# Hybrid decoder layer on 8 cores: each step of the mixer takes its own tile's logarithm, scan and exponentials; key and query products move to the end of VectorE's step

## The chip, the cores and the metric

The kernel runs on the 8 cores of one Trainium2 chip. Each core executes the same program on its own share of the data: one prompt of the batch (2,048 tokens) and 16 of the 128 sample sequences (8 tokens each). The metric is the device time in microseconds of the slowest core. Most of its work is done by five engines with a queue each: TensorE (PE, and PEld for its weight loads), VectorE (DVE), ScalarE (ACT), GpSimd (POOL) and SyncE (SP, which here only starts transfers). An engine runs its own instructions in the order in which they are written, and waits for the others by semaphores.

## The reference

One decoder layer, the same weights for prompts and samples, width 1,024:

```
h    = rmsnorm(x) ; proj = h @ w_in          # 8 column blocks of 512: rq rk rv rg hq hf hi hg
A (retention, 4 heads of 128):  q, k rotary; fixed decay gamma_h per head; v = rv
B (HGRN2, 4 heads of 128):      f = lb + (1 - lb) sigmoid(hf); log_f = log(f); k = 1 - f
                                q = silu(hq) / sqrt(128); v = hi
chunkwise for both:  b = cumsum(log g);  o = (q k^T * decay) v + (q exp(b)) S
                     S = S exp(b_last) + (k exp(b_last - b))^T v
o    = head_rmsnorm(o) * silu(gate) ; x = x + concat(o_A, o_B) @ w_out
x    = x + square(relu(rmsnorm(x) @ w_up)) @ w_down ; y = rmsnorm(x)
```

Outputs are y for prompt and samples and the four final states.

## The kernel before

**Tiles and stages.** A core's tokens are 17 tiles of 128: tiles 0 to 15 are the prompt, tile 16 holds the samples. The program has three stages. In the first (to about 73 us) the input weights arrive in 16 pieces and are cast, and tiles 0 and 1 are projected. Then comes the mixer: steps s = 2 to 16, each of which projects new tiles and carries tile j = s - 2 through scores, states, head norms and gates. Third, after a transition in which tiles 15 and 16 are finished, the output projection and the feed-forward part run over six blocks of up to three tiles (lines 1043 to 1147), with the sample states beside them.

**Column blocks.** The projection's eight blocks are called cb: 5 is hf, 4 is hq, 3 and 7 are the two gates, 0 and 1 the rotary query and key, 2 and 6 the two values. Blocks 5, 4, 3 and 7 are computed for a pair of tiles at once and for half of the heads at a time: "tile" i of them is heads 0 and 1 (i even) or heads 2 and 3 (i odd) of both tiles of the pair. So f, its logarithm, the scan, its exponentials and the key and query products numbered i hold half of the heads of two tiles, and a tile's key products are complete only when both numbers of its pair are done. An even step projects (5, s), (5, s+1), (4, s), (4, s+1), an odd one the gates of its pair; then both project blocks 0, 1, 2 and 6 of tile s. That is the eight projections of a step (`STEP`, line 382). They rotate through three banks (`RING`), and a projection waits until what read the bank three projections ago is done (`FREE`, line 377).

**One step, by engine; the order is written out by hand.**

TensorE (lines 870 to 897): eight projections, and between them, for tile j: `qk_transposes` and, behind the second projection, `kt_transposes` and `scores_ret`; `scores_hg`, `update_ret`; behind the fourth projection `out_ret`, `update_hg(j, 0)`; behind the fifth the transposes of h for tile s + 2 (steps 3 to 14); behind the sixth `sums_ret` (with the epsilon product), `out_hg`, `update_hg(j, 1)`; behind the seventh `sums_hg`; then the eighth. `sums_ret` and `sums_hg` write the same bank T1, one after the other, so `sums_hg` waits both for the square of its own outputs and for the logarithm that reads the retention sums out of the bank:

```
def sums_hg(j):                      # lines 855 to 858
    pe.wait_ge(a_sqh, j + 1)
    pe.wait_ge(a_lr, j + 1)
    pe.matmul(ps[T1], lhsT=ones, rhs=sqh, start=True, stop=True).then_inc(p_ssh, 1)
```

ScalarE (lines 1686 to 1728): copy of the second values, table load, four activations of the table set with silu and tanh on the first four projections of the step (with `cast_hg` of the step before among them), table load, `square_ret`, `cast_ret` and so on. `log_f(i)` is the logarithm of f; `exp_f(i)` waits for scan i and issues a small exponential of the chunk ends (L1595, not for tile 16) and two full ones (L1596, L1598), the second one behind a wait for the first. `rstd_ret` is the logarithm (L1624) and the exponential (L1626) of the retention norm, `rstd_hg` the same for the other heads (L1632, L1634). In an even step ScalarE runs log_f of s and s + 1, exp_f(s) ahead of `square_hg`, and exp_f(s + 1) at the end; in an odd step it runs none of them.

VectorE (lines 1328 to 1360): `copy_qkT`, in even steps `decay` (f from the tanh) of s and s + 1, masks, copies, states, `gated_ret` (L1232, waits for `square_ret`), then:

```
if first_half:                       # even s, lines 1345 to 1351
    scan(s); rotary(s, 0); kt_qt(s); rotary(s, 1)
    if s < 16: scan(s + 1)
else:
    kt_qt(s); rotary(s, 0); rotary(s, 1)
state_hg(j, 1); values_ret(s); gated_hg(j); normed(s + 3)
```

`scan(i)` (L1272) is the running sum of the logarithms and waits for `log_f(i)`; `kt_qt(i)` makes the key product (L1281) and the query product (L1286) and waits for the exponentials; `rotary(i, cb)` is two products (L1252, L1253) that free a bank of the ring.

GpSimd (lines 665 to 677): `decayed_ret`, `decayed_hg(j, 0)`, `rotated_q(s)` (behind rotary(s, 0)), `normed_ret(j)` (behind L1626), `rotated_k(s)`, `decayed_hg(j, 1)`, `normed_hg(j)`, and then starts two transfers that stage the feed-forward weights in memory (`stage`). SP starts all other transfers; x of tile i is loaded when `normed(i - 2)` has run.

Of the kernel before, what the change touches and what calls it, by code (L numbers as in the profile page):

```python
# [15 lines left out]
NT = 17  # L16
# [55 lines left out]
def build_nc():  # L72
# [40 lines left out]
    with ExitStack() as ctx:  # L113
# [175 lines left out]
        v_qtT = sem("v_qtT")  # L289
        v_ktT = sem("v_ktT")  # L290
# [436 lines left out]
        def _(pe):  # L727
# [43 lines left out]
            def qk_transposes(j):  # L771
# [6 lines left out]
                    mm = pe.transpose(out=PST(T0)[:, 4 + h, :], in_=ktm[j % 2][:, h, :], identity=ident)  # L778
                mm.then_inc(p_qk, 1)

            def kt_transposes(j):
                pe.wait_ge(v_ktT, j + 1)
                if j >= 1:
                    pe.wait_ge(a_lh, j)
                for h in range(4):
                    mm = pe.transpose(out=PST(T1)[:, h, :], in_=k_of(j, h), identity=ident)
                mm.then_inc(p_kt, 1)
# [7 lines left out]
                mm.then_inc(p_Ar, 1)  # L795

            def scores_hg(j):
                pe.wait_ge(v_qtT, j + 1)
                pe.wait_ge(v_ktT, j + 1)
                pe.wait_ge(v_ATm, j + 1)  # L800
                for h in range(4):
                    mm = pe.matmul(PS4(RA)[:, h, :], lhsT=k_of(j, h), rhs=q_of(j, h), start=True, stop=True)
                mm.then_inc(p_Ah, 1)
# [66 lines left out]
            for s in range(2, 17):  # L870

                j = s - 2
# [281 lines left out]
        def _(v):  # L1154
# [173 lines left out]
            for s in range(2, 17):  # L1328
                j = s - 2
                first_half = s % 2 == 0  # L1330
                copy_qkT(j)
                if first_half:
                    decay(s)
                mask_ret(j)
                copy_ktz(j, 0)
                if first_half and s < 16:
                    decay(s + 1)
                mask_hg(j)
                state_ret(j)
                copy_ktz(j, 1)  # L1340
                state_hg(j, 0)
                if s == 2:
                    normed(4)
                gated_ret(j)
                if first_half:
                    scan(s)
                    rotary(s, 0)
                    kt_qt(s)
                    rotary(s, 1)
                    if s < 16:  # L1350
                        scan(s + 1)
                else:
                    kt_qt(s)
                    rotary(s, 0)
                    rotary(s, 1)
                state_hg(j, 1)
                values_ret(s)
                gated_hg(j)
                if s + 3 < NT:
                    normed(s + 3)  # L1360
# [163 lines left out]
        def _(a):  # L1524
# [91 lines left out]
                    a.wait_ge(p_ssh, j)  # L1616
                a.activation(out=sqh, in_=ps[RO if j < 16 else 6], func=AF.Square).then_inc(a_sqh, 1)

            def rstd_ret(j):

                a.wait_ge(p_ssr, j + 1)
                if j >= 1:
                    a.wait_ge(g_ogr, j)
                a.activation(out=rsr, in_=ps[T1 if j < 16 else 7], func=AF.Ln, scale=1.0 / 128).then_inc(a_lr, 1)  # L1624
                a.wait_ge(a_lr, j + 1)
                a.activation(out=rsr, in_=rsr, func=AF.Exp, scale=-0.5).then_inc(a_rr, 1)  # L1626

# [58 lines left out]
            for s in range(2, 17):  # L1686
# [21 lines left out]
                    square_x(4)  # L1708
                square_ret(j)
                cast_ret(j)  # L1710
                if s % 2 == 0:
                    log_f(s)
                cast_hg(j, 0)
                if s % 2 == 0 and s < 16:
                    log_f(s + 1)
                if 2 < s < NT - 2:
                    copy_hT(s + 2)
                if s % 2 == 0:
                    exp_f(s)
                square_hg(j)  # L1720
                rstd_ret(j)
                if s == 2:
                    copy_hT(4)
                if s + 3 < NT:
                    square_x(s + 3)
                rstd_hg(j)
                if s % 2 == 0 and s < 16:
                    exp_f(s + 1)
            copy_vph(16)
            cast_hg(14, 1)  # L1730

# [71 lines left out]
            norm2(0, 1)  # L1803
            cast_hg(15, 0)
            copy_h2T(0, 0)
            rstd_ret(15)
            square_hg(15)
            copy_h2T(0, 1)
            rstd_hg(15)
# [146 lines left out]
```

## Time and profile before

| what | value |
|---|---|
| median of 3 runs | 918.62 us (918.48 to 920.37) |
| the profiled execution's own time | 919.04 us |
| its span, slowest core (core 0) | 917.2 us; the other cores 914.3 to 915.8 |
| TensorE busy | 863.2 us, 94% of the span |
| ScalarE busy | 444.4 us, 48% |
| VectorE busy | 434.3 us, 47% |
| GpSimd busy | 296.9 us, 32% |
| starts of steps 3 to 9 | 93.46, 111.58, 130.41, 148.53, 167.35, 185.66, 204.48 us |
| starts of steps 10 to 16 | 222.60, 241.42, 259.54, 278.37, 296.49, 315.32, 332.67 us |

The span runs from the first to the last instruction on the slowest core; the execution's own time has 1.84 us around it. A step's start is the start of its first projection on TensorE. A shown time is the start of an instruction (or of several alike in a row) in us from the span's start; the time in brackets behind an instruction is how long its engine sat idle ahead of it, and what released it. An instruction can start a little before the one ahead of it on its engine has ended, so durations overlap. Ends of matmuls are modelled.

### The profile page before, as it was taken

What the parts mean: (1) busy time and instruction counts of PE and PEld (TensorE: products, weight loads), DVE (VectorE), ACT (ScalarE), POOL (GpSimd) and SP (SyncE); (2) the same over time, 40 slices, a digit from 0 to 9 for tenths busy, and PEclk for the clock granted to TensorE, in tenths of its full rate; (3) what the DMA queues carried; (4) which work ended last, traced back from release to release, by engine and by line L of the source; (5) the groups of instructions that cost most, each with busy time, mean ns of one, the idle gap of its engine ahead of it and who ended that gap; (6) DMA issues with size and microseconds to landing.
All of it is one profiled execution on the core that took longest, in us unless ns stands there. A gap on an engine that the chain in (4) does not pass through costs nothing.

```text
span 917.2 us, 18221 instructions; the slowest of 8 cores (914.3 to 917.2 us)
## 1 busy us (share of the span) xinstructions
PE 863.2 (94%) x5986; PEld 520.3 (57%) x5986; DVE 434.3 (47%) x657; ACT 444.4 (48%) x818; POOL 296.9 (32%) x313
## 2 busy tenths in 40 slices
PE   2669999999999999899999999999999999999997
PEld 2336777667666774664456545654465445644763
DVE  3654776776767768421245132532266116721512
ACT  4655887887788765431236222631254114511421
POOL 2201655566546544331025200540055103610220
PEclk9979999999999999999999999999999999999999
DMA  8990699999995029575657975698459955885793
GB/s 262 331 303 24 88 130 138 133 131 128 130 144 79 1 81 320 199 243 194 229 192 256 314 249 189 228 326 304 152 200 302 312 193 183 284 289 180 220 319 132
DMA packets 36990, 186.04 MB, mean 203 GB/s; under 512 B 4514, under 2 KB 6818, under 8 KB 22436
## 3 DMA queue, kind: packets, MB, share of 16 engines
q1 hardware_dynamic: 32020, 166.01, 54.7%
q0 software_dynamic: 4880, 18.88, 17.3%
q8 instruction: 51, 0.84, 0.4%
q14 instruction: 39, 0.32, 0.1%
HBM read 185.92 MB, written 36.70 MB: 243 GB/s over the span
## 4 chain that ended last, share of the span: by engine, by line
PE 82%; ACT 6%; issue 4%; DMA 4%; DVE 2%; POOL 1%; SPq 0%; DVEq 0%; ACTq 0%; POOLq 0%
PE ps L1046 25%; PE ps L1094 23%; PE ps L747 11%; PE ps L757 7%; PE ps L942 5%; DMA wf<-w_in 3%; PE ps L1068 2%; DMA xt<-x 1%; PE ps L961 1%; POOL Sr L637 1%; ACT win L1553 1%; PE ps L917 1%; PE ps L986 1%; PE ps L1013 1%; PE ps L753 1%
## 5 line engine op out<-in xcount | busy, mean ns | idle before, releaser
L1046 PE MATMUL ps<-h2T,wring 128*128 128x384 bf16 (+1 forms) x1488 | 233.7, 317 | 0.0
L1094 PE MATMUL ps<-wring,aT 128*128 128x512 bf16 x960 | 212.3, 379 | 0.0
L718 POOL TENSOR_TENSOR aT<-rl 128x384 bf16<-128x384 f32 (+1 forms) x96 | 83.2, 867 | 363.6 <-ACT rl L1789 363.1
L1046 PEld LDWEIGHTS ps<-h2T,wring 128*128 128x128 bf16 x1488 | 144.3, 98 | 81.5
L1789 ACT ACTIVATE rl<-ps 128x384 f32<-128x384 f32 (+1 forms) x192 | 89.6, 473 | 143.1 <-PE ps L1046 138.4
L1094 PEld LDWEIGHTS ps<-wring,aT 128*128 128x128 bf16 x960 | 93.6, 98 | 110.2
L757 PE MATMUL ps<-win,ogT 128*128 128x512 bf16 x544 | 131.9, 389 | 13.0 <-ACT win L1553 13.0
L747 PE MATMUL ps<-ogT,win 128*128 128x256 bf16 x1024 | 124.8, 277 | 6.4 <-ACT win L1553 2.9
L1421 DVE TENSOR_TENSOR aT<-rl 128x384 bf16<-128x384 f32 (+1 forms) x96 | 61.4, 642 | 111.8 <-ACT rl L1789 111.0
L747 PEld LDWEIGHTS ps<-ogT,win 128*128 128x128 bf16 x1024 | 99.2, 99 | 24.4 <-issue 10.3
L757 PEld LDWEIGHTS ps<-win,ogT 128*128 128x128 bf16 x544 | 52.1, 100 | 70.1 <-issue 21.0
L1398 DVE TENSOR_TENSOR Xb<-Xb,ps 128x512 f32<-128x512 f32 x34 | 21.8, 683 | 104.5 <-PE ps L942 104.5
L1771 ACT ACTIVATE h<-Xb 128x1024 bf16<-128x1024 f32 x17 | 17.9, 1056 | 98.9 <-DVE Xb L1398 98.9
L1430 DVE TENSOR_TENSOR Xb<-Xb,ps 128x512 f32<-128x512 f32 x32 | 20.6, 684 | 92.8 <-PE ps L1094 70.5
L1780 ACT ACTIVATE h2T<-ps 128x1024 bf16<-128x1024 bf16 x17 | 17.4, 1022 | 74.7 <-PE ps L961 74.7
L942 PE MATMUL ps<-wout,ogT 128*128 128x512 bf16 x224 | 50.6, 379 | 0.0
L620 POOL TENSOR_TENSOR qrot<-rt,rt 128x256 bf16<-128x256 f32 x17 | 14.1, 829 | 89.4 <-DVE rt L1253 89.4
L637 POOL TENSOR_TENSOR Sr<-Sr,gtab 128x512 f32<-128x512 f32 x16 | 16.6, 1039 | 80.9 <-DVE Sr L1216 80.9
L642 POOL TENSOR_TENSOR Sh<-Sh,lastP 128x512 f32<-128x512 f32 x32 | 33.5, 1046 | 18.8 <-DVE Sh L1224 18.8
L1408 DVE SCALAR_TENSOR_TENSOR h<-Xb,ss,nffn 128x1024 bf16<-128x1024 f32 x17 | 22.2, 1306 | 33.0 <-ACT ss L1532 33.0
L942 PEld LDWEIGHTS ps<-wout,ogT 128*128 128x128 bf16 x224 | 21.7, 98 | 25.3
L1224 DVE TENSOR_TENSOR Sh<-Sh,ps 128x512 f32<-128x512 f32 x32 | 21.7, 678 | 15.0 <-PE ps L833 15.0
(176 smaller groups left out, 1157.6 us busy)
## 6 DMA issues: line engine op xcount, KB each, us to landing
wring<-wu_s SPq DMA_DIRECT2D x48, 1024.0 KB, 4.9
wring<-wd_s SPq DMA_DIRECT2D x48, 1024.0 KB, 9.1
wf<-w_in SPq DMA_DIRECT2D x16, 1024.0 KB, 11.8
xt<-x SPq DMA_DIRECT2D x17, 512.0 KB, 13.9
Xb<-x SPq DMA_DIRECT2D x17, 512.0 KB, 10.2
wu_s<-w_up POOLq DMA_DIRECT2D x8, 1024.0 KB, 24.8
wd_s<-w_down POOLq DMA_DIRECT2D x8, 1024.0 KB, 47.7
y<-Xb SPq DMA_DIRECT2D x16, 512.0 KB, 9.5
```

What stands on the lines that cost most here:

```text
L637: g.tensor_tensor(out=Sr, in0=Sr, in1=bc_last(gtab[:, 0, 1, :], 128), op=ALU.mult).then_inc(g_Sr, 1)
L642: g.tensor_tensor(out=Sh, in0=Sh, in1=last.broadcast_to([128, 4, 128]), op=ALU.mult).then_inc(g_Sh, 1)
L718: g.tensor_tensor(out=aT[:, f, 0:n], in0=rl[m % 4][:, 0:n], in1=rl[m % 4][:, 0:n], op=ALU.mult).then_inc(g_aT, 1)
L747: mm = pe.matmul(ps[bank][:, 256 * k:256 * k + 256].rearrange("p (i t) -> p i t", i=2), lhsT=win[n][:, kc, h * 128:(h + 1) * 128], rhs=hT[ ...
L757: mm = pe.matmul(ps[bank], lhsT=hT[:, i, kc, :], rhs=win[n][:, kc, :], start=kc == 0, stop=kc == 7)
L942: mm = pe.matmul(ps[bank], lhsT=ogT[:, i, mc, :], rhs=wout[:, mc, half * 512:(half + 1) * 512], start=mc == 0, stop=mc == 7)
L1046: mm = pe.matmul(ps[bank][:, 0:n], lhsT=wup[w % NR][:, kc, (f % 4) * 128:(f % 4 + 1) * 128], rhs=h2T[:, kc, 0:n], start=kc == 0, stop=kc == 7)
L1094: mm = pe.matmul(ps[2 * l + half], lhsT=aT[:, 4 * q + f, l * 128:(l + 1) * 128], rhs=wdn[w % NR][:, f, half * 512:(half + 1) * 512], start ...
L1398: op = v.tensor_tensor(out=xh, in0=xh, in1=ps[OP_BANKS[l][half] if b == 0 else 6 + half], op=ALU.add)
L1408: v.scalar_tensor_tensor(out=h2[t % 2], in0=Xb[b % 2][:, l, :], scalar=ss2[:, t % 2, :], in1=nffn, op0=ALU.mult, op1=ALU.mult).then_inc(v_ ...
L1421: v.tensor_tensor(out=aT[:, f, 0:n], in0=rl[m % 4][:, 0:n], in1=rl[m % 4][:, 0:n], op=ALU.mult).then_inc(v_aT, 1)
L1789: a.activation(out=rl[m % 4][:, 0:n], in_=ps[up_bank(b, f)][:, 0:n], func=AF.Relu).then_inc(a_rl, 1)
```

## The change

In each step, even or odd, ScalarE now takes log_f(s) and exp_f(s) of its own number s only, and VectorE runs rotary(s, 0), scan(s), rotary(s, 1) behind `gated_ret`. `kt_qt(s)` goes behind `values_ret(s)`, near the end of VectorE's step. `rstd_ret` is cut in two, `log_ret` ahead of `square_hg` and `root_ret` behind it (in the transition too, where the order stays as it was). TensorE's waits for key and query products ask for both numbers of the pair. The epsilon product of `sums_ret` stays. Nothing is computed otherwise than before, and no instruction is added or removed.

```diff
--- before.py
+++ after.py
@@ -778,8 +778,11 @@
                     mm = pe.transpose(out=PST(T0)[:, 4 + h, :], in_=ktm[j % 2][:, h, :], identity=ident)
                 mm.then_inc(p_qk, 1)
 
+            def pair_end(j):
+                return min(j // 2 * 2 + 2, NT)
+
             def kt_transposes(j):
-                pe.wait_ge(v_ktT, j + 1)
+                pe.wait_ge(v_ktT, pair_end(j))
                 if j >= 1:
                     pe.wait_ge(a_lh, j)
                 for h in range(4):
@@ -795,8 +798,8 @@
                 mm.then_inc(p_Ar, 1)
 
             def scores_hg(j):
-                pe.wait_ge(v_qtT, j + 1)
-                pe.wait_ge(v_ktT, j + 1)
+                pe.wait_ge(v_qtT, pair_end(j))
+                pe.wait_ge(v_ktT, pair_end(j))
                 pe.wait_ge(v_ATm, j + 1)
                 for h in range(4):
                     mm = pe.matmul(PS4(RA)[:, h, :], lhsT=k_of(j, h), rhs=q_of(j, h), start=True, stop=True)
@@ -1342,19 +1345,12 @@
                 if s == 2:
                     normed(4)
                 gated_ret(j)
-                if first_half:
-                    scan(s)
-                    rotary(s, 0)
-                    kt_qt(s)
-                    rotary(s, 1)
-                    if s < 16:
-                        scan(s + 1)
-                else:
-                    kt_qt(s)
-                    rotary(s, 0)
-                    rotary(s, 1)
+                rotary(s, 0)
+                scan(s)
+                rotary(s, 1)
                 state_hg(j, 1)
                 values_ret(s)
+                kt_qt(s)
                 gated_hg(j)
                 if s + 3 < NT:
                     normed(s + 3)
@@ -1616,12 +1612,14 @@
                     a.wait_ge(p_ssh, j)
                 a.activation(out=sqh, in_=ps[RO if j < 16 else 6], func=AF.Square).then_inc(a_sqh, 1)
 
-            def rstd_ret(j):
+            def log_ret(j):
 
                 a.wait_ge(p_ssr, j + 1)
                 if j >= 1:
                     a.wait_ge(g_ogr, j)
                 a.activation(out=rsr, in_=ps[T1 if j < 16 else 7], func=AF.Ln, scale=1.0 / 128).then_inc(a_lr, 1)
+
+            def root_ret(j):
                 a.wait_ge(a_lr, j + 1)
                 a.activation(out=rsr, in_=rsr, func=AF.Exp, scale=-0.5).then_inc(a_rr, 1)
 
@@ -1708,24 +1706,19 @@
                     square_x(4)
                 square_ret(j)
                 cast_ret(j)
-                if s % 2 == 0:
-                    log_f(s)
+                log_f(s)
                 cast_hg(j, 0)
-                if s % 2 == 0 and s < 16:
-                    log_f(s + 1)
                 if 2 < s < NT - 2:
                     copy_hT(s + 2)
-                if s % 2 == 0:
-                    exp_f(s)
+                exp_f(s)
+                log_ret(j)
                 square_hg(j)
-                rstd_ret(j)
+                root_ret(j)
                 if s == 2:
                     copy_hT(4)
                 if s + 3 < NT:
                     square_x(s + 3)
                 rstd_hg(j)
-                if s % 2 == 0 and s < 16:
-                    exp_f(s + 1)
             copy_vph(16)
             cast_hg(14, 1)
 
@@ -1803,7 +1796,8 @@
             norm2(0, 1)
             cast_hg(15, 0)
             copy_h2T(0, 0)
-            rstd_ret(15)
+            log_ret(15)
+            root_ret(15)
             square_hg(15)
             copy_h2T(0, 1)
             rstd_hg(15)
```

## Rows read from the trace of the kernel before

**Rows 1.** Stretches, TensorE alone: length, busy (instructions), granted clock, DMA share, GB/s.
```profile
36.00:73.00 37.00, 23.98 (x133) 0.86 0.82 275
148.53:167.35 18.82, 18.00 (x160) 1.00 0.96 132
167.35:185.66 18.31, 18.12 (x160) 1.00 1.01 133
93.46:332.67 239.21, 233.26 (x2060) 1.00 0.78 106
```

**Rows 2.** Waits of TensorE, 90 to 370 us: total, times, longest.
```profile
PE ps L858 <- ACT rsr L1624: 5.4, 8, 0.7
```

**Rows 3.** Timeline of TensorE, steps 6 and 7: start, us, instruction, [idle before].
```profile
152.47 0.39 PE L786 MATMUL ps<-ident,ktP 128*128 128x128 bf16 x4
...
165.12 0.38 PE L858 MATMUL ps<-sqh,ones 128*128 128x512 bf16 x1 [0.70 <-ACT rsr L1624]
...
183.71 0.38 PE L858 MATMUL ps<-sqh,ones 128*128 128x512 bf16 x1
```

**Rows 4.** Timeline of ScalarE, steps 6 and 7.
```profile
157.17 0.60 ACT L1567 ACTIVATE B<-ps 128x512 f32<-128x512 f32 x1 [1.59 <-PE ps L747]
...
162.56 0.21 ACT L1595 ACTIVATE lastP<-B 128x8 f32<-128x8 f32 x1
...
163.91 0.58 ACT L1617 ACTIVATE sqh<-ps 128x512 bf16<-128x512 f32 x1
164.39 0.59 ACT L1624 ACTIVATE rsr<-ps 128x512 f32<-128x512 f32 x1
...
176.44 0.60 ACT L1580 ACTIVATE gatehP<-ps 128x512 f32<-128x512 f32 x1 [1.60 <-PE ps L747]
...
182.08 0.60 ACT L1617 ACTIVATE sqh<-ps 128x512 bf16<-128x512 f32 x1 [1.12 <-PE ps L843]
```

**Rows 5.** Timeline of VectorE, step 6.
```profile
159.93 0.75 DVE L1232 SCALAR_TENSOR_TENSOR t1r<-ps,nwT,gateP 128x512 f32<-128x512 f32 x1 [1.31 <-ACT sqr L1611]
160.95 1.23 DVE L1272 TENSOR_TENSOR_SCAN B<-scanm,B 128x512 f32<-128x512 f32 x1 [0.27 <-ACT B L1586]
...
164.79 1.22 DVE L1286 SCALAR_TENSOR_TENSOR qtP<-B,B 128x512 bf16<-128x512 f32 x1
165.93 0.68 DVE L1252 TENSOR_TENSOR rt<-ps,cs 128x512 f32<-128x512 f32 x1
...
167.13 1.21 DVE L1272 TENSOR_TENSOR_SCAN B<-scanm,B 128x512 f32<-128x512 f32 x1
```

**Rows 6.** Timeline of ScalarE, step 2, step 16 and the transition.
```profile
85.25 0.58 ACT L1611 ACTIVATE sqr<-ps 128x512 bf16<-128x512 f32 x1
...
346.52 0.63 ACT L1596 ACTIVATE B<-B 128x512 f32<-128x512 f32 x1 [1.04 <-DVE B L1272]
...
367.64 0.58 ACT L1617 ACTIVATE sqh<-ps 128x512 bf16<-128x512 f32 x1
```

**Rows 7.** Timeline of VectorE, steps 2 and 16.
```profile
87.10 1.23 DVE L1272 TENSOR_TENSOR_SCAN B<-scanm,B 128x512 f32<-128x512 f32 x1 [0.17 <-ACT B L1586]
...
345.20 1.23 DVE L1272 TENSOR_TENSOR_SCAN B<-scanm,B 128x512 f32<-128x512 f32 x1 [0.28 <-ACT B L1586]
```

**Rows 8.** Timeline of TensorE, step 2, step 16 and the transition.
```profile
86.23 0.38 PE L851 MATMUL ps<-sqr,ones 128*128 128x512 bf16 x1 [0.66 <-ACT sqr L1611]
...
91.00 0.38 PE L858 MATMUL ps<-sqh,ones 128*128 128x512 bf16 x1 [0.46 <-ACT rsr L1624]
...
348.99 0.38 PE L858 MATMUL ps<-sqh,ones 128*128 128x512 bf16 x1 [0.71 <-ACT rsr L1624]
...
351.67 1.89 PE L917 MATMUL ps<-wout,ogT 128*128 128x512 bf16 x8 [0.57 <-DVE rt L1253]
...
368.47 0.38 PE L858 MATMUL ps<-sqh,ones 128*128 128x512 bf16 x1 [1.25 <-ACT sqh L1617]
```

**Rows 9.** Timeline of GpSimd, step 6.
```profile
167.41 1.46 POOL L620 TENSOR_TENSOR ktm<-rt,rt 128x256 bf16<-128x256 f32 x1 [0.27 <-DVE rt L1253]
```

## The prediction

> **What bounds the kernel now.** I read the table of stretches first. From 93.46 to 332.67 us, thirteen steps of the mixer (3 to 15), TensorE is busy 233.26 of 239.21 us at a granted clock of 1.00 [rows 1]. So TensorE sets the pace there and only its gaps can be gained or lost. Steps alternate: even step 6 takes 18.82 us, odd step 7 takes 18.31. Second, TensorE's waits: the largest one after 90 us is that of `sums_hg` (L858) for the logarithm of `rstd_ret` (L1624, the later `log_ret`), 5.4 us in 8 times, one per even step [rows 2]. Third, each engine's timeline through step 6 (from 148.53) and step 7 (from 167.35). In step 6 `sums_hg` starts at 165.12 after 0.70 us of idleness, which is 16.59 into its step; in step 7 it starts without a wait, at 16.36, and from there the next step is 1.95 away (183.71 to 185.66) [rows 1, 3].
>
> ScalarE shows why. In step 6 it runs two logarithms of f, the copy of the transposes, then the three exponentials of tile 6 (162.56), and only then the square (163.91) and the norm's logarithm (164.39). Those last two are what `sums_hg` needs: the logarithm frees its bank, the square is its operand. In step 7 no exponentials stand ahead, and the square sat idle 1.12 us waiting for TensorE [rows 4]. VectorE's timeline gives the rest: the scan of tile 6 started at 160.95, only 0.27 us after the logarithm let it; a second scan at 167.13 stands behind the rotary products at 165.93 [rows 5]. That long even queue makes VectorE late for step 7, whose last silu starts 9.09 into its step against 8.64 in step 6 [rows 4].
>
> **The change, part by part.** I count from a step's start T. The chain that ends in `sums_hg` begins with TensorE's fourth projection, which the last silu follows at T + 8.64 [rows 4]; then come the table load, `square_ret`, and on VectorE `gated_ret` at 11.40 [rows 5]. Nothing of this is edited.
>
> *Scan behind the first rotary.* `gated_ret` shows 0.75 us. Neighbours on VectorE overlap by 0.08 (two rotary products of 0.68 each fill 165.93 to 167.13, which is 1.20), so the next instruction can start at 12.07. Before, that was the scan, held to 12.42 by the logarithm [rows 5]. Now rotary(s, 0) goes first, and the scan starts at 13.27 and ends at 14.50. ScalarE follows a scan it waits for by 0.09 us (345.20 + 1.23 to 346.52) [rows 6, 7].
>
> *Exponentials, log_ret, square.* The last exponential's successor stands 1.35 us behind the first (162.56 to 163.91) [rows 4]. So: first exponential 14.59, `log_ret` 15.94, `square_hg` 16.43 (the spacing 163.91 to 164.39 of the same two instructions the other way round, 0.48, taken as 0.49), its end at 17.01. Splitting the norm's instructions only swaps the two things that TensorE wants both of, so it gains nothing by itself. The hop from a square to TensorE isn't in the even steps; it is bounded by three places: 0.14 behind the logarithm (164.98 to 165.12) [rows 3, 4], 0.25 in the tail (368.22 to 368.47), 0.40 in step 2 (85.83 to 86.23) [rows 6, 8]. I take 0.25, which is the same square on the same line. `sums_hg` then starts at T + 17.26, and the next step at T + 19.21.
>
> *Second logarithm away from the even step.* It took some 0.5 us ahead of the copy, and the copy let ScalarE go for the first exponential at 14.03 (162.56) [rows 4]. After the change ScalarE is free near T + 13.5 and waits for the scan until 14.59; the saving falls into that wait: 0. What the second scan and second exponentials cost behind the even step goes too. VectorE is early for the next step, which removes the odd step's 0.45 us; that gain is inside the figure, since the period is built from T + 8.64.
>
> *The odd step gets the whole chain.* It had 1.12 us of room before its square [rows 4]; the chain needs more, so odd steps take 19.21 us like even ones. Here is most of the price.
>
> *Key and query products at the end of VectorE's step.* Behind the scan VectorE has the second rotary pair (to 15.6), the state and the values (two instructions of about 0.6, to 16.8), then both products. They take 0.69 each and up to 1.22 where GpSimd runs beside them [rows 5]; with 1.22 they end at 19.3, about when the next step starts. TensorE's first use of a product is its key transposes, 3.94 us into a step (152.47) [rows 3]. VectorE then still has the gated head and the normed tile, some 1.6 us, and the next thing that it is asked for comes behind TensorE's transposes of the next step. Cost 0; without that cover a late product would cost what it is late. The waits for a whole pair (`pair_end`) ask for what the step before has issued: 0. Earlier rotary values free their bank at about 15.6 instead of near 18.6, so the next step's first projection doesn't wait.
>
> *GpSimd and SP.* GpSimd's rotated queries start as before behind the first rotary, its normed head waits for `root_ret` some 0.5 us later in the step and is needed by nobody in the next 20 us; the staging DMAs behind it on its queue slip by under 1 us a step and are first read after the mixer. SP's loads wait on the normed tiles and are a step ahead. No DMA is moved: 0.
>
> **Sum.** Thirteen steps of 19.21 are 249.73 us against 239.21 [rows 1]: +10.52. Step 2: the scan started at 87.10 after 0.17 of idleness, so the queue was free for it at 86.85 (86.93, less the overlap of 0.08). From there the chain is 1.20 + 1.23 + 0.09 + 1.35 + 0.49 + 0.58 + 0.25 = 5.19, which puts `sums_hg` at 92.04 instead of 91.00 and step 3, 1.95 on, at 93.99 instead of 93.46: +0.53. Step 16 lacks the small exponential (0.10): free at 345.20 - 0.28 - 0.08 = 344.84, plus 5.09 is 349.93 against 348.99, plus 1.95 is 351.88; before, the next work started at 351.67, after a wait of 0.57 for the rotary that now falls away: +0.21 [rows 7, 8]. Behind it the program is the same and TensorE-bound. Together +11.3 us on the profiled execution's 919.04: 930.3. That execution lies 0.42 above the median shown, so 929.9.
>
> Uncertain are the hop (0.14 makes it 1.7 less, 0.40 makes it 2.3 more over 15 steps) and some nine spacings of a few hundredths each, which repeat in each step: 0.3 us a step either way is 4.5. The forecast's own range is 924 to 936.
>
> **Rivals.** (a) *Faster:* the waits say that `sums_hg` waited for the norm's logarithm. With it ahead of the square and a second logarithm gone, the whole even wait (5.4 us) would go, and the 0.45 us of six odd steps, 2.7: 918.6 - 8.1 = 910.5. It decides at one point: the square must start by about T + 15.0 in both kinds of step; to break even (18.40 a step) by T + 15.6. I have 16.43. For it: the releaser that the profile names. Against it: the square has to wait for the same exponentials, and the scan ahead of those starts 0.85 us later than now. Chance 7%.
>
> (b) *No change:* the moved logarithm, scan and exponentials find room. ScalarE is idle over a microsecond in the odd step, and if the scan started at 12.42 as before, `sums_hg` would start at 16.41, a step would take 18.36, and the kernel about 918. Against it: the rotary stands ahead of the scan in VectorE's queue. The same sentence holds if the change did nothing at all. 4%.
>
> (c) *Slower still:* GpSimd's rotated queries now run beside the scan. In step 6 GpSimd's first rotary half took 1.46 us beside the scan at 167.13 while that scan kept 1.21 [rows 5, 9], so the scan wins where it starts first. Were one half (0.73) to get in front, each step would be 0.7 longer, 941. The Trainium skill, SBUF — State Buffer, "Who interferes with whom", has it that an instruction of VectorE with two SBUF inputs and a reading one of GpSimd exclude each other for their whole length, the earlier one holding the pair. By that rule the order of arrival decides, and the trace agrees with the 1.46 us. 5%.
>
> (d) *Clock:* TensorE's gap at `sums_hg` grows to about 1.4 us in each step. Its clock was 0.86 in the stretch from 36 to 73 us, where it was busy 23.98 of 37 us and waited for weights; with the gaps of the mixer as it is now it is 1.00 [rows 1]. One step at the lower level of 1.2 GHz instead of 2.4 would add about 16 us, 946. The Trainium skill, TensorE: Matmul & The Clock Gate, "HAM oscillation — how this bites in real kernels", tells of matmul kernels that fall back to the lower clock in each gap of their loop. 2%.
>
> **How the numbers follow.** The forecast has 82%, at 929.9. A measurement of this kernel can tell about 0.2% (1.8 us) from no change. Faster by more: (a) and a sliver of (b), 0.07; within: most of (b), 0.04; slower: 0.89. The range 924 to 936 leaves out the rivals, 18%, and is the forecast's own.
>
> **What would show it.** In the profile after: every step from 3 to 15 lasts about 19.2 us, even and odd alike; TensorE idles about 1.4 us before `sums_hg`, fifteen times, put down to the square of `square_hg` and not to the logarithm; ScalarE idles 0.5 to 1 us before its first exponential, released by the scan; the scan starts about 1.9 us after `gated_ret`, behind the rotary; the first projection of odd steps no longer waits. It would be wrong if odd steps stayed near 18.1, if the first exponential started before T + 13.8, or if TensorE waited for key products.

## The result and the profile after

The changed kernel takes 932.68 us (median of 4 runs, 931.8 to 933.7) against 919.05 for the kernel before (4 runs): a ratio of 1.0147, 95% interval 1.0129 to 1.0164. That is slower, by 13.6 us; the prediction had 929.9, in a range of 924 to 936. In some executions of a kernel the cores of one die show a lower granted clock and take longer; no median and no ratio here includes them. The profiled execution took 931.8 us (predicted 930.3), its slowest core, core 3, 930.3 of them from first to last instruction; the other cores took 927.2 to 929.9.

First the stretches of that core. Columns: length, then busy time and instructions of TensorE, its weight loads, VectorE, ScalarE and GpSimd, then the granted clock of TensorE, DMA share and GB/s. The first row is steps 3 to 14, the next two are steps 5 and 6, then come steps 15 and 16.

```profile
93.37:324.28 230.91, 214.27 (x1910) 153.53 (x1909) 158.10 (x252) 175.89 (x302) 127.02 (x126) 1.00 0.83 110
131.76:151.00 19.24, 17.83 (x161) 12.77 (x160) 12.37 (x19) 14.61 (x27) 10.83 (x12) 1.00 1.00 126
151.00:170.25 19.25, 17.84 (x161) 12.81 (x160) 13.76 (x23) 14.62 (x27) 10.84 (x12) 1.00 1.00 131
324.28:344.84 20.56, 18.35 (x153) 12.53 (x151) 11.42 (x18) 12.40 (x20) 10.21 (x11) 0.95 0.01 2
344.84:364.71 19.87, 18.23 (x216) 13.95 (x215) 12.45 (x22) 12.28 (x19) 8.30 (x8) 0.96 0.65 192
```

Odd step 5 and even step 6 last the same, 19.24 and 19.25 us, where steps of before alternated between 18.3 and 18.8 [rows 1]. TensorE idles 16.6 us in the first stretch; before, it idled 6 us in thirteen steps. Step 15 is longer than the rest, and its clock is 0.95: more on that below. TensorE's waits between 90 and 390 us (total, times, longest) name the place:

```profile
PE ps L861 <- ACT sqh L1613: 22.7, 16, 2.2
```

It is `sums_hg` (L861 now), which waits in every step, and for the square; the logarithm that was named in [rows 2] has left the list. TensorE's timeline of steps 6 and 7 shows the two waits, and the key transposes that read the late products (L789), which follow the projection with no idle time ahead of them:

```profile
151.00 1.91 PE L747 MATMUL ps<-ogT,win 128*128 128x256 bf16 x16
...
154.94 0.39 PE L789 MATMUL ps<-ident,ktP 128*128 128x128 bf16 x4
...
168.31 0.38 PE L861 MATMUL ps<-sqh,ones 128*128 128x512 bf16 x1 [1.41 <-ACT sqh L1613]
...
170.25 1.91 PE L747 MATMUL ps<-ogT,win 128*128 128x256 bf16 x16
...
187.55 0.38 PE L861 MATMUL ps<-sqh,ones 128*128 128x512 bf16 x1 [1.41 <-ACT sqh L1613]
```

VectorE's timeline of step 6, from `gated_ret` on: the rotary, then the scan without a wait, and the products (L1284, L1289) at the end.

```profile
162.40 0.75 DVE L1235 SCALAR_TENSOR_TENSOR t1r<-ps,nwT,gateP 128x512 f32<-128x512 f32 x1 [1.31 <-ACT sqr L1607]
163.06 0.68 DVE L1255 TENSOR_TENSOR rt<-ps,cs 128x512 f32<-128x512 f32 x1
163.66 0.68 DVE L1256 TENSOR_TENSOR rt<-ps,cs 128x512 f32<-128x512 f32 x1
164.26 1.22 DVE L1275 TENSOR_TENSOR_SCAN B<-scanm,B 128x512 f32<-128x512 f32 x1
...
167.76 0.69 DVE L1284 SCALAR_TENSOR_TENSOR ktP<-B,B 128x512 bf16<-128x512 f32 x1
168.36 0.69 DVE L1289 SCALAR_TENSOR_TENSOR qtP<-B,B 128x512 bf16<-128x512 f32 x1
```

ScalarE's timeline of the same step: the last silu, the logarithm of f (done 1.1 us before the scan starts), the first and last exponential, then the norm's logarithm and the square.

```profile
159.64 0.60 ACT L1563 ACTIVATE B<-ps 128x512 f32<-128x512 f32 x1 [1.60 <-PE ps L747]
...
162.56 0.62 ACT L1582 ACTIVATE B<-B 128x512 f32<-128x512 f32 x1
...
165.62 0.22 ACT L1591 ACTIVATE lastP<-B 128x8 f32<-128x8 f32 x1 [1.01 <-DVE B L1275]
...
166.45 0.63 ACT L1594 ACTIVATE B<-B 128x512 f32<-128x512 f32 x1
166.99 0.58 ACT L1620 ACTIVATE rsr<-ps 128x512 f32<-128x512 f32 x1
167.46 0.59 ACT L1613 ACTIVATE sqh<-ps 128x512 bf16<-128x512 f32 x1
```

Read downwards from 151.00, this is the forecast's chain. Counted from the step's start, predicted and measured: last silu 8.64 and 8.64, `gated_ret` 11.40 and 11.40, rotary 12.07 and 12.06, scan 13.27 and 13.26, first exponential 14.59 and 14.62, `log_ret` 15.94 and 15.99, square 16.43 and 16.46, `sums_hg` 17.26 and 17.31, next step 19.21 and 19.25.

The span grew by 13.1 us (917.2 to 930.3). Steps 3 to 15 took 251.47 us instead of 239.21 (+12.26), step 16 took 19.87 instead of 19.00 (+0.9), step 3 began at 93.37 instead of 93.46, and everything behind step 16 took 565.6 us against 565.5. The forecast had 10.52 of the 12.26; twelve steps have 0.4 more than forecast, and step 15 alone 1.35 more. TensorE's timeline of steps 15 and 16 on core 3:

```profile
341.93 0.38 PE L861 MATMUL ps<-sqh,ones 128*128 128x512 bf16 x1 [2.21 <-ACT sqh L1613]
342.14 2.90 PE L757 MATMUL ps<-win,ogT 128*128 128x512 bf16 x8
```

Step 15 has no transposes of h to do (0.45 us in others), so TensorE is through sooner, and `gated_ret`, with all of the chain behind it, is 0.35 us late: the gap is 1.41 + 0.45 + 0.35 = 2.21 us. The next eight matmuls take 2.90 us, elsewhere 1.89, and the first 32 of step 16 take 2.64, elsewhere 1.95: a fall of the clock. The same stretch of core 1, where the gap is just as long:

```profile
340.62 0.38 PE L861 MATMUL ps<-sqh,ones 128*128 128x512 bf16 x1 [2.21 <-ACT sqh L1613]
340.83 1.89 PE L757 MATMUL ps<-win,ogT 128*128 128x512 bf16 x8
```

Cores 0, 2 and 3 show a granted clock of 0.72 to 0.74 between 340 and 346 us, the other five 1.00. This costs the three about 1.7 us once (1.01 and 0.69). The rest of step 15's excess, 0.35, lies ahead of `gated_ret`, which starts 1.20 us behind the start of `square_ret` there, on all eight cores, and 0.85 behind it in steps 3 to 14. `square_ret` itself is on time. Experiments 1, 2 and 7 show the same 1.20 in step 15, and the kernel before has 0.85 there; what holds `gated_ret` stays open.

### The profile page after: what moved, and what is told of

It reads as the page before. It is cut to its first block, busy times and chain, and to the rows that moved or that the text cites. A ratio compares the mean times of both kernels' runs of the same rounds, so it can differ in the third digit from the quotient of the medians.

```text
span 930.3 us, 18221 instructions; the slowest of 8 cores (927.2 to 930.3 us)
## 1 busy us (share of the span) xinstructions
PE 864.1 (93%) x5986; PEld 521.5 (56%) x5986; DVE 430.0 (46%) x657; ACT 443.3 (48%) x818; POOL 301.6 (32%) x313
## 4 chain that ended last, share of the span: by engine, by line
PE 75%; issue 7%; ACT 6%; DVE 5%; DMA 4%; POOL 1%; DVEq 0%; ACTq 0%; SPq 0%; POOLq 0%
PE ps L1049 25%; PE ps L1097 22%; PE ps L747 10%; PE ps L945 5%; DMA wf<-w_in 4%; PE ps L757 4%; PE ps L1071 2%; DVE B L1275 2%; POOL Sr L637 1%; ACT rsr L1620 1%; ACT sqr L1607 1%; DVE Sr L1219 1%; ACT B L1592 1%; ACT sqh L1613 1%; PE ps L964 1%
## 5 line engine op out<-in xcount | busy, mean ns | idle before, releaser
L757 PE MATMUL ps<-win,ogT 128*128 128x512 bf16 x544 | 134.5, 395 | 11.0 <-ACT win L1549 10.4
L1426 DVE TENSOR_TENSOR Xb<-Xb,ps 128x512 f32<-128x512 f32 x32 | 20.6, 684 | 92.8 <-PE ps L1097 70.5
L620 POOL TENSOR_TENSOR qrot<-rt,rt 128x256 bf16<-128x256 f32 x17 | 24.9, 1466 | 70.4 <-DVE rt L1256 70.4
L637 POOL TENSOR_TENSOR Sr<-Sr,gtab 128x512 f32<-128x512 f32 x16 | 16.6, 1039 | 83.2 <-DVE Sr L1219 83.2
L648 POOL TENSOR_TENSOR ogT<-t1r,rsr 128x512 bf16<-128x512 f32 x16 | 23.6, 1474 | 33.2 <-ACT rsr L1624 33.2
```

Of the source, the lines that this page charges most:

```text
L620: g.tensor_tensor(out=dv[:, :, 0, :], in0=x_cos[:, :, 0, :], in1=x_sin[:, :, 1, :], op=ALU.subtract)
L637: g.tensor_tensor(out=Sr, in0=Sr, in1=bc_last(gtab[:, 0, 1, :], 128), op=ALU.mult).then_inc(g_Sr, 1)
L648: g.tensor_tensor(out=ogT[:, j, 0:4, :], in0=heads(t1r), in1=heads(rsr), op=ALU.mult).then_inc(g_ogr, 1)
L757: mm = pe.matmul(ps[bank], lhsT=hT[:, i, kc, :], rhs=win[n][:, kc, :], start=kc == 0, stop=kc == 7)
```

## The experiments

Each ratio is to the kernel before as it ran beside the experiment: its median was 919.0 us beside 1 to 4 and 917.9 beside 5 to 10. Between experiments, ratios and step lengths compare better than times.

**1. The scan ahead of the first rotary.** One line of VectorE's order in the changed kernel.

```diff
                 gated_ret(j)
-                rotary(s, 0)
                 scan(s)
+                rotary(s, 0)
```

> The changed kernel with scan(s) ahead of rotary(s, 0) again, the rest as changed. Theory: the step's length is that of one chain, from the fourth projection over gated_ret, scan, exponentials and square to sums_hg; the rotary stands in it with 1.20 us, of which 0.35 would be a wait for the logarithm anyway. So each step loses 0.85 us: 19.25 becomes 18.4, and the kernel about 919 to 920 (ratio to the kernel before 1.000 to 1.002), with odd and even steps alike. Rival: the cost lies in the exponentials on ScalarE alone, whose queue is full; then the order on VectorE matters little and it stays near 932. Rival two: the late key products cost it; then 932 as well.

Measured: 922.0 us (10 runs), ratio 1.0031 (1.0021 to 1.0041); steps of 18.67 us. Idle time before `sums_hg` falls from 1.41 to 0.58 us, the 0.85 that the forecast gave the rotary but for 0.02; the steps fall by 0.58. The scan's place is thus most of the price. The 0.26 not gained come at the other end of the loop. VectorE's timeline:

```profile
166.40 1.57 DVE L1284 SCALAR_TENSOR_TENSOR ktP<-B,B 128x512 bf16<-128x512 f32 x1
167.90 1.21 DVE L1289 SCALAR_TENSOR_TENSOR qtP<-B,B 128x512 bf16<-128x512 f32 x1
...
169.69 1.56 DVE L1170 TENSOR_SCALAR hbf<-xt,ss 128x1024 bf16<-128x1024 f32 x1
171.17 0.68 DVE L1186 COPY qkT<-ps 128x1024 bf16<-128x1024 bf16 x1
```

The products take 1.57 and 1.21 us instead of 0.69 each, the normed tile 1.56 instead of 0.96. The copy of the transposes ends late, and the scores that read it start 4.42 us into the step instead of 4.16, which delays the last silu and all behind it (experiment 9 comes back to this). In step 15 the gap is 1.02 us, and the clock is 1.00 there.

**2. The exponentials behind the square.** One line of ScalarE's order in the changed kernel.

```diff
-                exp_f(s)
                 log_ret(j)
                 square_hg(j)
                 root_ret(j)
+                exp_f(s)
```

> The changed kernel with exp_f(s) behind log_ret, square_hg and root_ret, ahead of square_x. Theory: the chain no longer holds the scan and the exponentials; the square is free when TensorE's outputs are (about 14.3 into the step), sums_hg starts at its natural time near 15.7, a step takes about 17.7 us instead of 19.25. Thirteen steps save 20 us, steps 2 and 16 some 1.5 each, step 15 also its slow matmuls: about 908 to 910, ratio 0.989. The exponentials end near 16.7, when VectorE comes to the key products, so these don't wait. Rival: ScalarE's queue is full (14.6 of 19.25 us busy, with three waits for projections), so the next step's tanh is late and frees its bank late: 913 to 920. Rival two: VectorE waits for the exponentials ahead of the key products, and the next step's copies are late: the same range.

Measured: 906.65 us (4 runs), ratio 0.9865 (0.9847 to 0.9883), faster than both kernels and than the 908 to 910 of the theory. TensorE alone, over steps 3 to 14, and its timeline around `sums_hg`:

```profile
92.71:304.84 212.13, 212.13 (x1910) 153.87 (x1909) 167.75 (x253) 175.14 (x302) 134.92 (x126) 1.00 0.91 119
```

```profile
161.47 0.38 PE L861 MATMUL ps<-sqh,ones 128*128 128x512 bf16 x1
...
163.42 1.91 PE L747 MATMUL ps<-ogT,win 128*128 128x256 bf16 x16
```

TensorE is busy for all of the 212.13 us: steps of 17.68, even and odd, with no idle time. So nothing but the path scan, exponentials, square made the steps longer; one logarithm a step and products at the end cost TensorE nothing here. The last exponential ends at 162.33, and the key product behind it doesn't wait:

```profile
162.51 0.70 DVE L1284 SCALAR_TENSOR_TENSOR ktP<-B,B 128x512 bf16<-128x512 f32 x1
```

**3. The split alone, on the kernel before.** Here and in 5 and 8 the edit is made to the kernel before.

```diff
+                log_ret(j)
                 square_hg(j)
-                rstd_ret(j)
+                root_ret(j)
```

> The kernel before with one edit alone: log_ret ahead of square_hg, root_ret behind it. Theory: sums_hg wants both, and the pair takes the same time in either order; only the hop differs, 0.25 behind the square against 0.14 behind the logarithm, so each even step is 0.1 us longer: 919 to 920, ratio 1.000 to 1.001. Rival: the logarithm was what the wait was put down to, so taking it half a microsecond forward saves that in 8 even steps: 915, ratio 0.996.

Measured: 919.9 us (9 runs), ratio 1.000 (0.9987 to 1.0012). The wait of even steps stays, 0.80 us instead of 0.70, and has changed its name:

```profile
164.73 0.58 ACT L1624 ACTIVATE rsr<-ps 128x512 f32<-128x512 f32 x1
165.21 0.59 ACT L1617 ACTIVATE sqh<-ps 128x512 bf16<-128x512 f32 x1
```

```profile
166.05 0.38 PE L858 MATMUL ps<-sqh,ones 128*128 128x512 bf16 x1 [0.80 <-ACT sqh L1617]
```

TensorE needs both instructions, so the order of the two only decides which one the profile names. Rival (a) falls. The 0.10 us by which `sums_hg` is later doesn't show in the step, which keeps its 18.82 us: in the even steps of this order the next step's first projection waits for the second rotary anyway, until 1.95 + 0.28 us behind `sums_hg` in the kernel before (165.12 to 167.35). The hop from the square's end (165.80) to TensorE is 0.25, and was 0.14 from the logarithm's [rows 3, 4].

**4. The square ahead of the norm's logarithm, in the changed kernel.**

```diff
                 exp_f(s)
-                log_ret(j)
                 square_hg(j)
+                log_ret(j)
                 root_ret(j)
```

> The changed kernel with square_hg ahead of log_ret again (both behind the exponentials). Theory: sums_hg waits for the logarithm instead of the square, 0.59 + 0.14 behind its start against 0.59 + 0.25, so each step is 0.1 us shorter: 1.5 us in all, 930 to 932, ratio 1.012 to 1.014. Rival: the split is worth the half microsecond for which it was made, and undoing it costs 0.5 us a step: 939 to 940.

Measured: 931.42 us, ratio 1.0130 (1.0109 to 1.0152); steps of 19.14 us, 0.11 shorter, the wait 1.30 us and put down to the logarithm again. The intervals of the two ratios overlap, so the medians don't decide it; the steps' lengths do, 19.14 us in ten of the eleven steps 4 to 14: the split costs a tenth of a microsecond a step where both follow the exponentials.

```profile
151.96 0.38 PE L861 MATMUL ps<-sqh,ones 128*128 128x512 bf16 x1 [1.30 <-ACT rsr L1620]
```

**5. The products at the end of the step, on the kernel before**, with the waits for a pair. The lines shown are those of the even steps; in the odd ones `kt_qt(s)` moves to the same place.

```diff
                     rotary(s, 0)
-                    kt_qt(s)
                     rotary(s, 1)
...
                 values_ret(s)
+                kt_qt(s)
```

> The kernel before with one part alone: kt_qt(s) behind values_ret(s), with the waits for the pair. Theory: the products are used a step later, so their place costs TensorE nothing; but in the even steps VectorE no longer waits 0.8 us for the exponentials ahead of the second rotary, so the rotary ends near 16 instead of 18.6 into the step, the next step's first projection doesn't wait (0.28) and its scores don't come late (0.45). Seven pairs save about 0.7 each, 5 us: 914, ratio 0.995. Rival: late products and longer waits cost something: 919 or more. Rival two: the products beside GpSimd take 1.2 to 1.6 each and make VectorE late for the next copy, as in the run with the scan first: 917 to 918.

Measured: 916.63 us (11 runs), ratio 0.9991 (0.9981 to 1.0001): nearly nothing, and not the 5 us of the theory; rival two had the cause. Even steps take 18.69 us, odd ones 18.24. The wait of a first projection is gone and `sums_hg` still waits its 0.70 us in the even steps, but the products take 1.20 and 1.22 us, the copy is late by what they add, and the scores wait for it:

```profile
166.46 1.20 DVE L1284 SCALAR_TENSOR_TENSOR ktP<-B,B 128x512 bf16<-128x512 f32 x1
167.58 1.22 DVE L1289 SCALAR_TENSOR_TENSOR qtP<-B,B 128x512 bf16<-128x512 f32 x1
```

```profile
171.10 0.38 PE L797 MATMUL ps<-qkT 128*128 128x128 bf16 x4 [0.41 <-DVE qkT L1186]
```

**6. Both rotaries ahead of the scan, in the changed kernel**: the suspected cost doubled.

```diff
                 rotary(s, 0)
-                scan(s)
                 rotary(s, 1)
+                scan(s)
```

> The changed kernel with both rotaries ahead of scan(s). Theory: what stands ahead of the scan goes into each step with its full length, so a step grows by 1.20 us to 20.45, 15 steps by 18 us: 950 at full clock. TensorE's gap ahead of sums_hg grows to 2.6 us; the one gap of 2.2 us in step 15 of the changed kernel was followed on three of eight cores by matmuls at the lower clock (eight of them in 2.90 us instead of 1.89). If such a gap is what does it, this now happens in many steps and costs up to 1.7 us each: 950 to 976, with a granted clock below 1.00 in the mixer. Rival: the slow matmuls of step 15 were a chance event; then the clock stays at 1.00 and the kernel at 950. Rival two: the scan isn't in the chain that counts; then 932.

Measured: 973.5 us, ratio 1.0613 (1.0597 to 1.0629), at the upper end of what was expected. On the slowest core, core 4, step 3 is 20.7 us long and the later ones are 21.5 to 23.6. TensorE alone, a stretch of 40 us, and its timeline where one step ends:

```profile
152.00:192.00 40.00, 33.43 (x270) 0.87 0.85 124
```

```profile
155.11 3.62 PE L757 MATMUL ps<-win,ogT 128*128 128x512 bf16 x8 [3.35 <-ACT sqh L1613]
158.53 2.99 PE L747 MATMUL ps<-ogT,win 128*128 128x256 bf16 x16
```

Eight matmuls take 3.62 us instead of 1.89, sixteen take 2.99 instead of 1.91. The records of `sums_hg` itself are missing on this core, so the 3.35 us hold its time too. Behind the first gap, in step 3, the eight matmuls still took 1.89 us; behind the next ones 2.66 to 3.62.

Core 0 has steps at the full clock, and so shows what the order costs by itself:

```profile
136.10:156.91 20.81, 17.84 (x161) 1.00 0.98 126
199.44:222.93 23.49, 20.51 (x161) 0.86 1.02 127
```

At 1.00 a step takes 20.81 us, 1.56 more than in the changed kernel, and its gap is 2.97 us, not the 2.6 expected. The second rotary pair is 1.25 of it. The other 0.31 is the scan, which takes 1.53 us here and not 1.22: GpSimd's rotated queries now start ahead of it, as rival (c) of the prediction had feared (core 4, step 4):

```profile
127.61 0.73 POOL L621 TENSOR_TENSOR qrot<-rt,rt 128x256 bf16<-128x256 f32 x1
127.89 1.53 DVE L1275 TENSOR_TENSOR_SCAN B<-scanm,B 128x512 f32<-128x512 f32 x1
```

So the gap is as long with the clock at 1.00 as with a lower one, and what a step takes beyond 20.81 us, up to 2.8 us, goes with the lower clock. The same gap of 2.97 us didn't lower it every time: on core 0 three steps in a row, from 115.29 to 177.77, show 1.00.

**7. The scan first in step 15 only, in the changed kernel.**

```diff
                 gated_ret(j)
+                if s == 15:
+                    scan(s)
                 rotary(s, 0)
-                scan(s)
+                if s != 15:
+                    scan(s)
```

> The changed kernel with scan ahead of rotary in step 15 only. Theory: that step's chain is 0.85 us shorter, and its gap ahead of sums_hg is about 1.4 us instead of 2.2, so the clock doesn't fall there and another 1.7 us comes back on the cores where it did: about 930.2, ratio 1.012; the granted clock from 324 to 345 us is 1.00 on all cores. Rival: the clock falls there whatever the gap; then 931.8.

Measured: 928.9 us, ratio 1.0121 (1.0106 to 1.0136). Step 15 takes 18.41 us instead of 20.56, its gap is 1.02 us, and all eight cores show a clock of 1.00 from 320 to 345 us. The slow matmuls went with the gap. The gap is shorter than the 1.4 us expected: `gated_ret` is late in this step, so the logarithm is done before the scan can start, and the full 1.20 us of the rotary is saved instead of 0.85.

**8. The exponentials behind the square, on the kernel before.**

```diff
-                if s % 2 == 0:
-                    exp_f(s)
                 square_hg(j)
                 rstd_ret(j)
+                if s % 2 == 0:
+                    exp_f(s)
```

> The kernel before with one edit alone: exp_f(s) of the even steps behind square_hg and rstd_ret. Theory: sums_hg no longer waits (0.86 less in even steps), but the products of tile s stand in the middle of VectorE's even step and now wait until about 16.8 into it; the second rotary behind them ends near 20.4 and holds the bank of the next step's first projection, so an even step takes about 20.6 us instead of 18.8: 930, ratio 1.012 to 1.014. It gains only together with the late products and the step's own scan. Rival: sums_hg was the only bound; then 7 us less, 912.

Measured: 933.5 us (5 runs), ratio 1.0170 (1.0151 to 1.0188). `sums_hg` doesn't wait any more, but VectorE does, with the second rotary behind it:

```profile
168.91 0.80 DVE L1281 SCALAR_TENSOR_TENSOR ktP<-B,B 128x512 bf16<-128x512 f32 x1 [2.60 <-ACT B L1598]
```

```profile
171.65 1.91 PE L747 MATMUL ps<-ogT,win 128*128 128x256 bf16 x16 [2.33 <-DVE rt L1253]
```

The key product stands between the rotaries there and waits 2.60 us for the exponential; the second rotary's bank comes free late, and the next step's first projection idles 2.33 us. Even steps take 20.17 us, less than the 20.6 expected. The total is above the forecast all the same, as the gap of 2.33 us costs clock: of the 56 odd steps 3 to 15 of the eight cores, 21 have a granted clock of 0.91 or 0.92 and are 1.1 to 1.5 us longer than the others. On the slowest core these are three, about 4 us of the 15.6. Steps 7 and 9 on it:

```profile
171.65:189.77 18.12, 17.95 (x159) 1.00 1.00 134
209.94:229.27 19.33, 19.33 (x159) 0.91 1.01 129
```

This is what the late products of the change are good for: ScalarE's better order pays only with them.

**9. Scan first and the products between the rotaries, in the changed kernel**, to ask after the 0.26 us of experiment 1.

```diff
-                rotary(s, 0)
                 scan(s)
+                rotary(s, 0)
+                kt_qt(s)
                 rotary(s, 1)
                 state_hg(j, 1)
                 values_ret(s)
-                kt_qt(s)
```

> The changed kernel with the scan ahead of the first rotary, and the key and query products between the two rotaries instead of at the end of VectorE's step. It asks where the last 0.26 us a step of the kernel with the scan first went (18.67 a step instead of 18.41). Theory: the products at the end run beside GpSimd (1.57 and 1.21 us instead of 0.69 each), VectorE's normed tile after them too, and its copy of the transposes is late for the scores. Between the rotaries the products should take about 0.7 each; steps of 18.4 us, the scores' start back at 4.16 into the step, median about 919, ratio 1.000. Rival: products between the rotaries make the second rotary, the state and the values later by at least 1.4 us and leave VectorE as late for the next step as it is; steps stay at 18.6 to 18.7, about 922.5, ratio 1.003 to 1.005.

Measured: 923.98 us, ratio 1.0057 (1.0041 to 1.0072); steps of 18.79. The theory had the cause of the 0.26 us right and the total wrong. The scores start 4.16 us into the step again (154.96, in the step from 150.80) and `gated_ret` 11.39, so the late copy was what experiment 1 had lost. By the chain alone a step would take 18.4 us. The products are shorter together than in experiment 1 (2.09 us against 2.78), but the first waits 0.61 us for the exponential, and the second rotary behind them frees its bank so late that the next step's first projection starts 0.37 us later than the matmuls ahead of it allow: 18.79. VectorE's timeline, and TensorE's waits:

```profile
166.23 0.87 DVE L1284 SCALAR_TENSOR_TENSOR ktP<-B,B 128x512 bf16<-128x512 f32 x1 [0.61 <-ACT B L1594]
167.03 1.22 DVE L1289 SCALAR_TENSOR_TENSOR qtP<-B,B 128x512 bf16<-128x512 f32 x1
```

```profile
PE ps L747 <- DVE rt L1256: 2.9, 13, 0.3
```

**10. Scan first and exponentials behind the square, in the changed kernel**: the edits of 1 and 2 together.

```diff
-                rotary(s, 0)
                 scan(s)
+                rotary(s, 0)
...
-                exp_f(s)
                 log_ret(j)
                 square_hg(j)
                 root_ret(j)
+                exp_f(s)
```

> The changed kernel with both orders turned: scan ahead of the first rotary, exponentials behind the square. Theory: with the exponentials behind the square sums_hg waits for nothing and TensorE is busy through the step, so the scan's place no longer matters: steps of 17.68 us and 906.7 us, ratio 0.986 to 0.987, as with the exponentials behind alone. Rival: an earlier scan lets the exponentials end earlier and the products start earlier, but the first rotary 1.2 us later holds back TensorE or GpSimd somewhere in the next step, as a late VectorE did with the scan first; 0.1 to 0.3 us a step, 908 to 911.

Measured: 911.92 us, ratio 0.9935 (0.9921 to 0.9948); steps of 18.20 us, 0.52 more than in experiment 2. The rival was right in kind, and its price was beyond its upper end. VectorE and TensorE:

```profile
160.33 1.23 DVE L1275 TENSOR_TENSOR_SCAN B<-scanm,B 128x512 f32<-128x512 f32 x1 [0.28 <-ACT B L1582]
...
165.04 1.10 DVE L1284 SCALAR_TENSOR_TENSOR ktP<-B,B 128x512 bf16<-128x512 f32 x1
```

```profile
170.27 0.38 PE L797 MATMUL ps<-qkT 128*128 128x128 bf16 x4 [0.36 <-DVE qkT L1186]
```

From `gated_ret` to the copy of the transposes VectorE needs 10.04 us (159.30 to 169.34) where experiment 2 needs 9.26 (157.14 to 166.40). Of the 0.78 more, 0.28 is the scan's wait for the logarithm, which the rotary ahead of it had filled, and 0.40 the longer key product. So the rotary ahead of the scan, the costly place in the changed kernel, is the better one once the exponentials stand behind the square.

## Why the prediction came out as it did

**The bound and the chain held.** Every term of the step's sum came within 0.05 us, in even and odd steps from 3 to 14. That odd steps get the whole chain is shown by their equal length. Experiment 1 took the scan's delay out and experiment 2 the exponentials' place, and `sums_hg` followed by the amounts that the chain gives.

**"The hop ... I take 0.25"** measured 0.26 (168.05 to 168.31). With 0.03 at the first exponential and a few hundredths between, the step came 0.04 longer than forecast, 0.4 us in twelve steps.

**"Thirteen steps of 19.21"** is the step that missed: it treated step 15 as the others. That step took 1.35 us more than forecast. 0.35 of it is the late `gated_ret`, whose cause is open. The other 1.0 is the lower clock behind a gap of 2.21 us, which is that long because the step also lacks the transposes of h; step 16 took 0.7 more, by the same fall. Experiment 7 shows that the clock stays at 1.00 when the scan is first in that one step and the gap only 1.02 us.

**Rival (d), the clock,** was priced as one whole step at the lower level, 16 us. It came in part: once, on three cores of eight, for 1.7 us. That a gap at `sums_hg` can cost clock was right; the price was ten times too large, as the clock was back within 2.64 us of the next step, and the place was a gap that the forecast hadn't worked out. In the steps with the gap of 1.4 us that the forecast named, the clock stayed at 1.00.

**Step 2's +0.53** was right (21.02 against 20.50 us on the cores profiled); the prologue ahead of it was 0.6 us shorter on this core, which hid a part of the miss.

**The late products at a cost of 0** held in this kernel and not in others. They took 0.69 us each, the lower bound: GpSimd idled from 166.69 to 168.71, and they ran from 167.76 to 169.05. The cover named in the forecast, "the gated head and the normed tile, some 1.6 us", is thin: with the scan first it was overrun by 0.26 us a step. I had also expected 919 to 920 us of that experiment and got 922.0.

**The split "gains nothing by itself"** is shown by experiment 3. It even costs 0.11 us a step in the changed order (experiment 4), the longer hop behind a square; the forecast had that hop in its sum but didn't put it down to the split.

**Rival (c), GpSimd in front of the scan,** didn't happen in this kernel (in experiment 6 it did, for 0.31 us). VectorE's scan started first and kept 1.22 us, and GpSimd paid:

```profile
164.55 1.45 POOL L620 TENSOR_TENSOR qrot<-rt,rt 128x256 bf16<-128x256 f32 x1 [2.27 <-DVE rt L1256]
```

## What to carry to other kernels

Follow the whole queue between the last shared input and the instruction that the bounding engine waits for, and not the one instruction that the profile names as its releaser: here two were needed, and swapping them renamed the wait. Two orders on two engines have to be judged together: exponentials behind the square cost 1.7% in the old order of VectorE (about a quarter of it clock) and gained 26 us in the new one (932.7 to 906.7), and a rotary ahead of the scan cost 0.58 us a step in one case and saved 0.52 in the other. When a chain sets the step, look for the step that has less work for the bounding engine, as its gap is the longest.

## What the runs showed of the hardware

- **The clock and the gaps.** Gaps of 0.58 to 1.49 us, once a step, never lowered the granted clock in the mixer, nor did one of 1.64 us in step 16. A gap of 2.21 us behind steps with gaps of 1.41 lowered it on three of eight cores, with the same instructions and the same gap on all; 2.10 us (experiment 4) did so on three cores as well. Gaps of 2.33 us in every second step (experiment 8) lowered it behind 21 of 56. Gaps of 2.97 us in each step (experiment 6) brought it to 0.87 over 40 us on one core, while another kept 1.00 through three such steps in a row. The Trainium skill, TensorE: Matmul & The Clock Gate, "HAM oscillation — how this bites in real kernels", describes kernels whose clock falls in the waits between groups of matmuls; experiment 6 agrees, with its 3.62 us for eight matmuls, though not behind every gap.
- **The same product takes 0.69 to 1.57 us.** `ktP<-B,B`, two operands in SBUF, took 0.69 in the changed kernel, 0.70, 0.87, 1.10, 1.20 and 1.57 in others, by where GpSimd's instructions stood. The Trainium skill, SBUF — State Buffer, "Who interferes with whom", lets the one that issues first keep the shared ports for its whole length; the scan's 1.22 beside GpSimd's 1.45 agrees in direction. Not to the full length, though: the scan ended at 165.48 and GpSimd at 166.00, 0.52 us later, where such a half takes 0.73 by itself. A product's time from a trace is the time of its place, and moves with it.
- **A copying conversion varies as well.** The normed tile (128x1024, one f32 operand in SBUF) took 0.96 us in the changed kernel and 1.56 in experiments 1 and 2. GpSimd was at work beside it in all three; that its instructions are the cause is not shown.
- **The hop from ScalarE to TensorE** was 0.25 to 0.26 us behind a square that writes the operand, and 0.14 behind a logarithm that only frees the bank.
